# Down projections whose split weights go round three slots instead of two

### What is the reference?

```python
h2 = _rmsnorm(x, norm2_g)
return x + (jax.nn.silu(h2 @ w_gate) * (h2 @ w_up)) @ w_down
...
gate, up = jnp.split(hn @ w_ffn_in[i], 2, axis=-1)
x = x + (jax.nn.silu(gate) * up) @ w_ffn_out[i]
```

### Which lines change?

In the down projections chunk number s of an output pair goes to slot `slots2[s % 3]` (`extra` and the two halves of `wsp`), and its split waits for the chunk three back. GpSimd's loop over the down chunks makes two passes of 12 splits each in place of six of four; TensorE reads each chunk from the same slot. The first chunk of a second-kind mixer, which goes to `extra`, now waits for the chunk three back instead of four. The sums and their order stay as they were.

```diff
+            def down_splits(c, r):
+
+                with pool.Fori(0, 2) as i:
+                    for s in range(12):
+                        split(c + i * 12 + s, i * 3 + r + s // RAW, s % RAW, slots2[s % 3], 3)
+
-            with pool.Fori(C_WO // RAW + 1, C_B2 // RAW) as i:
+            with pool.Fori(C_WO // RAW + 1, C_DN // RAW) as i:
                 for s in range(RAW):
                     split(i * RAW + s, i, s)
+            down_splits(C_DN, C_DN // RAW)
...
-                split(c0, r0, 0, slots2[0], 4)
+                split(c0, r0, 0, slots2[0], 3)
...
-                with pool.Fori(L_WO // RAW + 1, C_LAYER // RAW) as i:
+                with pool.Fori(L_WO // RAW + 1, L_DN // RAW) as i:
                     for s in range(RAW):
                         split(c0 + i * RAW + s, i + r0, s)
+                down_splits(c0 + L_DN, r0 + L_DN // RAW)
...
-                        chunk(c1 + i * 6 + s, s, psA[:, m, :], lambda h, kt: hid[:, h, q * KT + kt, :], rows, q == 0, q == 2)
+                        chunk(c1 + i * 6 + s, s, psA[:, m, :], lambda h, kt: hid[:, h, q * KT + kt, :], rows, q == 0, q == 2, slot=slots2[s % 3])
...
-            def chunk(c, s, dst, rhs, kts=KT, first=True, last=True, ready=None):
+            def chunk(c, s, dst, rhs, kts=KT, first=True, last=True, ready=None, slot=None):
...
-                w = wsp[:, s % SPLIT]
+                w = half(s % SPLIT) if slot is None else slot
...
-                        i = mm(dst, w[:, wh, kt, :], rhs(xh, kt), start=first and kt == 0 and n == 0,
+                        i = mm(dst, w[:, wh, kt * P:(kt + 1) * P], rhs(xh, kt), start=first and kt == 0 and n == 0,
```

### What did one profiled run look like?

How to read it: one execution, slowest core, us unless ns; L and a number is a source line. 1 busy time by engine, 2 the same in 40 slices (tenths; PEclk the granted TensorE clock), 3 DMA queues, 4 the chain that set the end, 5 groups by cost and what they waited for, 6 DMA issues and landing times.

```text
span 2619.8 us, 37780 instructions
## 1 busy us (share of the span) xinstructions
PE 2548.9 (97%) x12947; PEld 2158.4 (82%) x12947; DVE 1209.1 (46%) x2275; ACT 834.2 (32%) x1473; POOL 1158.3 (44%) x586
## 2 busy tenths in 40 slices
PE   7989999999999999999999999999999999999998
PEld 6788888887888887899888888887899888888877
DVE  6556666664432221277775422211577765322211
ACT  4456555673221110144444211100244443211101
POOL 4334530000377778800000777788400003877786
PEclk8989989999999999999999999999999999999999
DMA  7321113333333332322222233332322222333332
GB/s 156 106 45 33 33 33 97 89 89 83 92 96 96 96 92 88 108 69 69 69 87 87 84 94 97 96 95 88 98 79 71 69 81 81 97 96 96 94 94 76
DMA packets 422188, 222.87 MB, mean 85 GB/s; under 512 B 59504, under 2 KB 420268, under 8 KB 422060
## 3 DMA queue, kind: packets, MB, share of 16 engines
q1 hardware_dynamic: 419100, 218.03, 29.3%
q10 hardware_dynamic: 2960, 3.22, 0.4%
HBM read 212.86 MB, written 2.10 MB: 82 GB/s over the span
## 4 chain that ended last, share of the span: by engine, by line
PE 86%; DVE 7%; ACT 3%; issue 2%; POOL 1%; DMA 0%; DVEq 0%; ACTq 0%; POOLq 0%
PE psA L1055 46%; PE psB L1078 13%; PE psA L1078 10%; PE psA L1311 5%; PE psB L1311 4%; PE psO L959 3%; PE psB L940 2%; PE psB L916 1%; POOL b L745 1%; DVE b L2001 1%; DVE b L2149 1%; DVE b L1661 0%; ACT b L2452 0%; DVE b L2041 0%; POOL b L743 0%
## 5 line engine op out<-in xcount | busy, mean ns | idle before, releaser
L1055 PE MATMUL psA<-b,b 128*128 128x512 f32 x5616 | 1289.6, 391 | 14.4 <-POOL b L745 10.6
L1055 PEld LDWEIGHTS psA<-b,b 128*128 128x128 f32 x5616 | 1053.1, 188 | 248.8 <-POOL b L745 19.7
L743 POOL TENSOR_TENSOR b<-b,b 128x1024 fp32r<-128x1024 f32 x239 | 453.9, 1899 | 1221.1 <-PE psA L1055 1037.9
L745 POOL TENSOR_TENSOR b<-b,b 128x1024 fp32r<-128x1024 f32 x239 | 591.5, 2475 | 18.8
L1078 PE MATMUL psB<-b,b 128*128 128x512 f32 (+4 forms) x1626 | 367.4, 384 | 7.7 <-DVE b L1885 4.5
L1078 PEld LDWEIGHTS psB<-b,b 128*128 128x128 f32 (+2 forms) x1626 | 299.1, 195 | 68.2 <-DVE b L1885 4.9
L1078 PE MATMUL psA<-b,b 128*128 128x512 f32 x1356 | 324.7, 394 | 0.0
L1450 DVE SCALAR_TENSOR_TENSOR b<-psA,b 128x512 f32<-128x512 f32 x152 | 104.7, 691 | 461.3 <-PE psA L1055 457.5
L1078 PEld LDWEIGHTS psA<-b,b 128*128 128x128 f32 x1356 | 252.1, 188 | 54.5 <-issue 1.0
L1461 DVE TENSOR_TENSOR b<-b,psA 128x512 f32 x48 | 33.0, 688 | 346.1 <-PE psA L1055 346.1
L2335 ACT ACTIVATE b<-b,b (+1 forms) x56 | 40.5, 724 | 453.4 <-DVE b L1461 446.9
(11 more groups left out here) (271 smaller groups left out, 2197.2 us busy)
## 6 DMA issues: line engine op xcount, KB each, us to landing
b<-in_w_in SPq DMA_DIRECT2D x296, 256.0 KB, 3.0
b<-in_w_ffn_in SPq DMA_DIRECT2D x176, 256.0 KB, 3.1
b<-in_w_ffn_out SPq DMA_DIRECT2D x64, 256.0 KB, 2.9
b<-in_w_out SPq DMA_DIRECT2D x48, 256.0 KB, 3.0
b<-in_w_gate SPq DMA_DIRECT2D x44, 256.0 KB, 3.1
b<-in_w_up SPq DMA_DIRECT2D x44, 256.0 KB, 3.2
b<-in_w_down SPq DMA_DIRECT2D x32, 256.0 KB, 2.9
b<-in_w_ffn_out SPq DMA_DIRECT2D x32, 192.0 KB, 2.5
```

Source lines behind the costliest of these rows:

```text
L743: nc.gpsimd.tensor_tensor(w[:, 0], wraw[:, s], ones[:, 0:1].broadcast_to([P, KT * P]), ALU.mult).then_inc(w_hi.sem, 1)
L745: nc.gpsimd.tensor_tensor(w[:, 1], wraw[:, s], hi_f(w[:, 0]), ALU.subtract).then_inc(w_lo.sem, 1)
L1055: i = mm(dst, w[:, wh, kt, :], rhs(xh, kt), start=first and kt == 0 and n == 0, stop=last and kt == kts - 1 and n == 2)
```

### How long did it take before?

| | |
|---|---|
| time, median of 3 runs | 2621.91 us (2620.65 to 2622.44) |
| the profiled execution's own time | 2621.62 us |
| its span in the trace | 2619.8 us |
| TensorE matmuls busy | 2548.9 us (97%) |
| GpSimd busy | 1158.3 us (44%) |
| mean granted TensorE clock | 0.984 |

### Did it help?

The kernel needs nearly the same time, 0.4% less.

| | before | after |
|---|---|---|
| median | 2622.18 us (8 runs, 2618.38 to 2626.18) | 2612.66 us (8 runs, 2607.89 to 2617.31) |
| ratio, 95% interval | | 0.996 [0.995, 0.997] |
| profiled execution, its own time | 2621.62 us | 2607.89 us |
| its span | 2619.8 us | 2606.1 us |

The change makes the kernel faster, by 9.5 us between these medians, where about 17 had been forecast; the time lies 1.2 us above the predicted range. The profiled execution of after is the fastest of its eight, so the distance of the two spans, 13.7 us, is larger than that of the medians.

A forecast was written before the change was run, and what follows sets the result against it. TensorE was taken to set the time, with one wait left in the down projections. Removing it saves 0.5 to 0.87 us 21 times, 10.6 to 18.3 us, taken as 17: 2605 us, range 2601.5 to 2611.5.

The forecast's parts named there:

- the wait for the split bounds the down projections, and that a third slot removes it: Down projections: TensorE waits 0.5 us 21 times, 10.6 us in all; a split may begin one chunk earlier, removing this.
- a wait costs more than it lasts, 17 us for 10.6 us of shown idle time: Down projections: the wait also drains and refills TensorE's pipeline; 0.5 to 0.87 us saved 21 times, 17 taken.
- GpSimd keeps up with three slots, in longer loops: Down projections: GpSimd needs about 13 us, 13.5 with one stretched operation, for three chunks, under TensorE's 15.
- The way to the other side: Down projections: GpSimd falls behind 2 us in each of 24 outputs, costing 30 us more, 2652 us; slower: 0.02.
- an output then goes at the pace of the gate and up products, 14.9 us, and 17 us are saved: Down projections: an output falls from 15.80 us towards 14.9; 10.6 to 18.3 us saved over 21 times, 17 taken.
- 575 matmuls took 130 us, 0.226 each, so 66 would take 14.9: Gate and up products' unbroken window gives the matmul pace, applied to the 66 matmuls of a down output.
- Nothing is added but longer loop bodies: Down projections: the third slot was taken to bring no further cost beyond the unrolled loops.

### Why was the prediction wrong?

The change made the kernel faster because TensorE no longer waits for a split in the down projections. It gained less than forecast because the third slot lies where matmuls are slower, and because the executions by which it was measured lost some 4 us elsewhere, as the part on the remaining 3 us below shows.

**That the wait for the split bounds the down projections, and that a third slot removes it: right.** TensorE waited 21 times for GpSimd's split, 10.6 us, always in front of an output's first chunk, since with two slots this chunk is split while the short third one runs. With the third slot the waits are gone. With the third slot kept and the wait put back the kernel took 2623.71 us, against 2608.83 for the change and 2622.83 before on the same chip (ratio to before 0.9999 [0.9988, 1.0009]). This is the main cause of the measured gain: an output takes 15.96 us with the wait and 15.16 without it, 16.8 us in 21 periods. The slot by itself takes 4.4 us back, and 12.4 us are left in the down projections of the traces.

**That a wait costs more than it lasts, 17 us for 10.6 us of shown idle time: right.** A wait of 0.49 to 0.52 us makes an output 0.80 to 0.83 us longer, shown twice, by one kernel with all the waits put back and by one with a single wait left in each down projection. The idle time is counted from the end of the last matmul, 0.389 us after its start, while in an unbroken stream the next one starts after 0.227; so 0.16 us are lost that aren't shown as idle. And the first matmuls behind the wait start 341, 240 and 235 ns apart instead of 227, which with the next ones is the other 0.17 us. The Trainium skill, "TensorE: Matmul & The Clock Gate", section "Step-by-step: what each phase is for", says that in an unbroken stream the drain of one matmul overlaps the fill of the next and that an isolated matmul can't hide it; the trace agrees, with matmuls of 0.389 us that start 0.227 us apart in the stream, and 0.886 across a wait of 0.50.

**That GpSimd keeps up with three slots, in longer loops: right.** It idles 0.66 and 1.09 us in an output. The way to the other side, in which it would fall behind by 2 us an output, didn't happen: in the trace TensorE waits for no split of a down projection.

**That an output then goes at the pace of the gate and up products, 14.9 us, and 17 us are saved: this step failed.** It is the step "575 matmuls took 130 us, 0.226 each, so 66 would take 14.9", and behind it the sentence "Nothing is added but longer loop bodies". An output takes 15.16 us. The pace was read from stages that use only the two old slots, while the third slot lies where TensorE's matmuls run slower: its chunk goes at about 234 ns a matmul, the others at 227. That costs 0.2 us in all 24 outputs, 4.4 to 4.8 us, a term that the sum put at nothing. With the third slot at another place (the kernel otherwise that of the change) the output took 14.96 us and the kernel 2603.94 us, against 2621.88 before beside it; its 21 periods are shorter by 331.43 - 314.14 = 17.3 us than before the change, which is the sum that had been predicted, without this cost. The trace before had shown it: in a mixer, a chunk in that slot has matmuls of 397 ns in the median, one in an old slot 389.

**The remaining 3 us, 9.5 measured against 12.4 in the traces, belong to the scatter of the runs, which the range didn't allow for.** Six more executions of the same kernel gave 2608.83 us, 14.0 less than the kernel before beside them and inside the range of 2601.5 to 2611.5. So it was chance on which side of the bound the median fell, and the step above was wrong either way. VectorE's first addition to the residual in the first tail is a mark ahead of which the change alters nothing. With the time from this mark to the end, as each trace has it, taken off the medians, 697.0 to 698.2 us are left in eight sets of runs and 702.0 in the first eight executions of the change: these lost about 4 us outside the changed stages. Against that, both traces of the change have one low-clock stretch less in the last two mixers, which gives back 1.7 us. Single traces scatter as well: the mark lay at 694.98 us in the trace of the kernel before and at 695.44 and 700.19 us in the two of the change. Of the first eight executions those at a granted clock of 0.981 took 5 to 9 us more than those at 0.987, but what the 4 us were lost by stays open.

**Not settled** is why the place is slow. It isn't alignment to 64 bytes: moved by 32 bytes, the slot gave 15.15 us an output. It isn't the position in the loop: given to the second chunk, the slot made that one slow. It isn't the order of the waits and of GpSimd's writes, which stayed as they were when the slot was moved to byte 118912. It is tied to the place: there, and not at byte 218080 of the partition, it was as fast as the others. Only these places were tried, so whether it is the high address or something about its neighbours stays open; the moving operand `hid` reached up to byte 209024 in the kernel before and wasn't slow there.

### What carries over to other kernels?

A buffer more removes a wait wholly when the mean rates already fit and only one short step in the cycle doesn't: here 13 us of splitting against 15 of matmuls for three chunks. Price such a wait by the distance of outputs with and without it, not by the idle time shown. And look at what the new buffer costs where it lies: the old uses of the same place in the trace before tell it, by the durations of their matmuls. In the Trainium skill, "Perfetto Trace Analysis", section "Optimization Strategy" says that the same gap repeating on the engine that should be saturated can mean that there isn't enough SBUF or PSUM for the next tile, the number of buffers being one reason; the trace agrees, with 21 gaps of 0.5 us that a third slot took away.

### What did the runs show of the hardware?

- The stationary operand's place in SBUF changes the pace of matmuls: 231 to 238 ns from byte 218080, 231 to 236 from 218048, 226 to 228 from 118912, between the starts of successive matmuls, for the same 128x128 weights in fp32r and the same moving operand of 512 columns. PEld itself is 188 ns in the median in all of them.
- Two successive matmuls across a wait of 0.50 us start 0.886 us apart, and the next ten or so are slower by some ns before the pace is 227 again.
